# Forming the high half of a split operand on ScalarE from the residual and the gain, at eleven norms of a four-layer trunk

## The chip, the cores and the metric

The kernel runs as one program on one core of a Trainium2 chip. The metric is the device time of one execution in microseconds, the median of several runs. Five instruction queues work side by side: PE (TensorE, with its weight loads listed apart as PEld), DVE (VectorE), ACT (ScalarE), POOL (GpSimd) and SP (SyncE, which here only starts DMAs). They meet through semaphores: one engine's instruction raises a counter when it ends, and another engine's instruction waits for a count.

## The reference, cut to what matters

The trunk has four layers over a residual `h` of 264 tokens (256 of a prompt, 8 of a sample group) by 1024 features. Each layer is three steps, each with a norm in front:

```
for i in range(DEPTH):                                   # DEPTH = 4
    xn = rmsnorm(h, W['norm_mix'][i]);  h = h + mixer(xn)          # SSD, MoBA, RG-LRU, SSD
    hn = rmsnorm(h, W['norm_mlp'][i]);  h = h + square(relu(hn @ w_up)) @ w_down
    gate = sigmoid(rmsnorm(h, W['norm_ple'][i]) @ w_gate);  h = h + (p[i] @ w_proj) * gate
y = rmsnorm(h, W['norm_final'])
```

`rmsnorm(h, g)` is `h * rsqrt(mean(h*h) + eps) * g`, with `g` one factor for each feature. All is float32. That makes thirteen norms: number 3i, 3i+1 and 3i+2 in layer i, and the final one, number 12.

## The kernel before, in words

**Products in three passes.** `h` lies transposed: features on the 128 partitions, eight tiles (two form a pair, so there are four pairs, r = 0 to 3), 264 tokens along the free axis. Each float32 product is taken as three products of a shorter type: both operands are split into a high and a low half, and `project` (L565 to L567) issues high x high, high x low and low x high for each 128x128 block of weights. A weight chunk (1024 rows by 256 columns, 1 MB) is loaded by SP into one of four buffers `raw`. ACT makes its high half, `whi`, by a rounding copy of 2048 elements a partition (`split`, L1114), and DVE makes the low half, `wlo`, by a subtraction (L1941). There are two buffers of each, so ACT can begin on the chunk after next only when PE is through with the chunk that holds the buffer, and DVE follows ACT.

**The activations' split.** The rsqrt of a norm is applied after the product, so what is multiplied is `h` times the gain. For each pair r and norm n the steps are: DVE updates `h` (`add_h` at L2105 after a mixer, L2612 and L2615 in `down`, L2628 to L2636 in the gate stage); DVE writes `xg = h * colA` with two instructions of 264 elements (`gained`, L1996) and raises `s_xg`; ACT waits for `s_xg` and copies `xg` to the high half with one instruction of 528 elements (`high`, L1139), raising `s_xh`; DVE waits for `s_xh` and subtracts, `xg - high` (`low`, L2006), raising `s_xl`. The halves are `xH`, `xL`, or `pH`, `pL` at the norm ahead of the gate. POOL also waits for `s_xg`: at the norms after a mixer and after `down` it squares the pair (L1593, from `h`) and adds it to the running sum (L1595). At the norms after a gate ACT does the square (L1180) and POOL only the sum (L1637).

**The order of work around the split.** Every queue is in order and its order is written out by hand.

- `splits_out` on ACT and `evacs_out` on DVE run the stages that end in `h` (`ssd_out`, `wo`, `lru_out`, `down`). For most pairs the weight split of the turn stands ahead of `high` and `low`. In the last turn of an unrolled body (u = U - 1) it is the other way round: `high`, then the weight split; `low`, then the weight split. In `down` a pair needs four chunks, so this is so at r = 1 and r = 3; in `ssd_out` at r = 1 and r = 3; in `wo` and `lru_out` at r = 3.
- In the gate stage ACT does for each u: the sigmoid's Tanh (L1544), the weight split, `high`, the square. DVE does: the scaled copy out of the accumulator (L2628), `low` of the pair before, the gating product (L2633, which waits for the Tanh), the update of `h`, `gained`, and for r = 1, 2 the weight split; for r = 3 `low` and then the weight split.
- In `lru_out` ACT also copies out rows of the recurrent state (`lrow`, `hrow`, L1496 and L1497) after the first pair. SP stores them, and only when all stores have ended does it load the first weights of `up`.
- PE begins the stage behind a norm with the first chunk in pairs of tiles, so it needs `xL` of the last pair only late in it, and then sums the squares over partitions (`norm_sum`).
- The stages `down` of layers 1 and 2 are loops with register-held addresses; in layers 0 and 3, and in all the other stages named here, the body is written out.

Norm 0 is formed at the start from the input, and norm 12 is only scaled, not split.

Of the kernel before, what the change touches and what calls it, by code (L numbers as in the profile page):

```python
# [22 lines left out]
ALU = mybir.AluOpType  # L23
ACT = mybir.ActivationFunctionType
AX = mybir.AxisListType.X
ds = bass.ds
# [55 lines left out]
def build_trunk(nc, t_in, t_out):  # L82
    stages, total = plan()
    stage = {(s["layer"], s["name"]): s for s in stages}
    ctx = ExitStack()
    with ctx:
# [3 lines left out]
        def sem(name):  # L90
            return ctx.enter_context(nc.semaphore(name))
# [6 lines left out]
        h = sb("h", [P, KT, T])  # L98
# [9 lines left out]
        colA = sb("colA", [P, 104])  # L108
# [44 lines left out]
        xg = at("xg", [P, KT, T], x0)  # L153
        xH = at("xH", [P, KT, T], x0 + KT * TILE_B, F32R)
# [77 lines left out]
        ml, m0 = row(0, [("aH", [P, 32, T], F32R), ("aL", [P, 32, T], F32R)])  # L232
# [28 lines left out]
        s_mm = sem("s_mm")  # L261
        s_ev = sem("s_ev")
        s_xg, s_xh, s_xl = sem("s_xg"), sem("s_xh"), sem("s_xl")
        s_ssq, s_var, s_std = sem("s_ssq"), sem("s_var"), sem("s_std")
        s_stored = sem("s_stored")
        s_const, s_load, s_load2, s_tp0 = sem("s_const"), sem("s_load"), sem("s_load2"), sem("s_tp0")
# [134 lines left out]
        def split_input(n):  # L401

            return (pin["pH"], pin["pL"]) if n % 3 == 2 else (xH, xL)
# [10 lines left out]
        def gain_col(n):  # L414

            return 96 if n == 3 * DEPTH else 32 * (n % 3) + KT * (n // 3)
# [685 lines left out]
        def _(act):  # L1102
            fn = nc.scalar.activation
# [30 lines left out]
            def high(n, r):  # L1134

                if n == 3 * DEPTH:
                    return
                act.wait_ge(s_xg, r + (4 * n + 1))
                fn(split_input(n)[0][:, ds(r * 2, 2), :], xg[:, ds(r * 2, 2), :], ACT.Copy).then_inc(s_xh, 1)  # L1139

            def splits_out(st, n, after=None):

# [789 lines left out]
        def _(dve):  # L1932
# [67 lines left out]
            def low(n, r):  # L2000

                if n == 3 * DEPTH:
                    return
                hi_, lo = split_input(n)
                dve.wait_ge(s_xh, r + (4 * n + 1))
                V.tensor_tensor(lo[:, ds(r * 2, 2), :], xg[:, ds(r * 2, 2), :], hi_[:, ds(r * 2, 2), :].bitcast(F32), ALU.subtract).then_inc(s_xl, 1)  # L2006

            def late(q, k, e):
# [584 lines left out]
            def mlp_ple(i):  # L2593
# [17 lines left out]
                def down(r, p):  # L2611
                    V.tensor_tensor(ml["t1"][:], G[p][:, :, 0:T], bc(rstd[:], 2), ALU.mult).then_inc(s_ev, 1)  # L2612
                    dve.drain()
                    hr = h[:, ds(r * 2, 2), :]
                    V.tensor_tensor(hr, hr, ml["t1"][:], ALU.add)  # L2615

                def late_part(it, u):
                    if 8 * it + u in LATE_DOWN:
# [4 lines left out]
                for r in range(4):  # L2623
                    if r == 0:
                        split(st, 0, r)
                        rms(3 * i + 2)
                    dve.wait_ge(s_mm, st["g0"] + r + 1)
                    V.tensor_tensor(t1[:], G[(r + st["c0"]) % 2][:, :, 0:T], bc(rstd[:], 2), ALU.mult).then_inc(s_ev, 1)  # L2628
                    if r:
                        low(3 * i + 3, r - 1)  # L2630
                    dve.wait_ge(s_tg, 4 * i + r + 1)
                    dve.wait_ge(s_pj, 4 * i + r + 1)
                    V.scalar_tensor_tensor(t1[:], t1[:], 1.0, A[(r + 1) % 2][:, :, 0:T], ALU.add, ALU.mult).then_inc(s_pje, 1)  # L2633
                    dve.drain()
                    hr = h[:, 2 * r:2 * r + 2, :]
                    V.scalar_tensor_tensor(hr, t1[:], 0.5, hr, ALU.mult, ALU.add)  # L2636
                    gained(3 * i + 3, r)
                    if r in (1, 2):
                        split(st, 0, r)
                    if r == 3:  # L2640
                        low(3 * i + 3, r)
                        split(st, 0, r)
# [47 lines left out]
```

## Time and profile before

| | |
|---|---|
| median of 3 runs | 1838.21 us (1836.68 to 1839.57) |
| profiled execution | 1840.39 us, span 1838.6 us, granted TensorE clock 0.966 |
| PE | 1699.0 us busy (92%) |
| PEld | 1599.5 us busy (87%) |
| DVE | 1300.9 us busy (71%) |
| ACT | 979.2 us busy (53%) |
| POOL | 551.4 us busy (30%) |

A timeline row of the trace gives the start and the duration in us, the engine, the line, the operation, the output and the input, how many instructions are merged, and in brackets the idle time of the engine before it with what ended that idle time. A group row of the lines view gives the busy time in us and the mean ns of one instruction. Matmul ends are modelled; gaps of PE are read more safely from PEld.

### The profile page before, as it was taken

The page shows a single profiled execution, that of the slowest core. Times are in us where ns is not written, and L with a number is a line of the kernel's source. Part 1 is how long each engine was busy: PE and PEld are TensorE (multiplying, and loading weights), DVE is VectorE, ACT ScalarE, POOL GpSimd, SP SyncE. Part 2 cuts the span into 40 slices and gives each one's busy share as a digit, 9 for nine tenths or more (in the row PEclk, how much of TensorE's full clock was granted, in tenths as well). Part 3 has the DMA queues.
Part 4 walks back from the last instruction along what each step waited for, and adds up shares of the span by engine and source line. Part 5 has one row for each costly group of instructions (what it writes and reads, how often), then busy time and mean ns, then how long its engine had stood idle before and what let it go on. Part 6 is the DMA issues. An engine that isn't in the chain of part 4 may idle for free.

```text
span 1838.6 us, 35219 instructions
## 1 busy us (share of the span) xinstructions
PE 1699.0 (92%) x13375; PEld 1599.5 (87%) x13375; DVE 1300.9 (71%) x2622; ACT 979.2 (53%) x1768; POOL 551.4 (30%) x547
## 2 busy tenths in 40 slices
PE   7998899999999366899999979999999988999998
PEld 7998689999999233699999979999999977999997
DVE  6998978657668785455557875554789799776565
ACT  4557546755345675255435645533455665667443
POOL 2502424541221433144112124411240133355111
PEclk9999999999999687899999989999999999999999
DMA  7767378885687999665555436555457755678750
GB/s 224 217 196 257 90 216 256 257 269 202 228 287 266 370 328 411 208 205 183 180 165 162 161 118 212 182 177 167 144 162 235 239 165 166 204 254 271 241 195 25
DMA packets 292434, 390.51 MB, mean 212 GB/s; under 512 B 9162, under 2 KB 259218, under 8 KB 292198
## 3 DMA queue, kind: packets, MB, share of 16 engines
q1 hardware_dynamic: 254884, 254.90, 43.8%
q0 software_dynamic: 37232, 133.63, 21.0%
q8 instruction: 88, 1.44, 0.3%
q14 instruction: 54, 0.44, 0.1%
q10 hardware_dynamic: 176, 0.09, 0.0%
HBM read 365.96 MB, written 23.22 MB: 212 GB/s over the span
## 4 chain that ended last, share of the span: by engine, by line
PE 67%; DVE 16%; issue 5%; ACT 4%; DMA 3%; POOL 2%; DVEq 1%; POOLq 1%; ACTq 0%; SPq 0%
PE G L565 20%; PE G L566 20%; PE G L567 20%; DVE wlo L1941 4%; ACT whi L1114 2%; PE A L1050 2%; PE A L524 1%; DMA pg<-in_cache_k 1%; POOL ac L1872 1%; DVE stz L2182 1%; PE A L899 1%; DVE pg L2340 1%; DVE stx L2182 1%; DVE pg L2338 1%; DVE seg L2240 1%
## 5 line engine op out<-in xcount | busy, mean ns | idle before, releaser
L1941 DVE TENSOR_TENSOR wlo<-raw,whi 128x2048 fp32r<-128x2048 f32 x234 | 549.5, 2348 | 271.6 <-ACT whi L1114 271.3
L1114 ACT ACTIVATE whi<-raw 128x2048 fp32r<-128x2048 f32 x234 | 447.9, 1914 | 502.9 <-PE G L567 498.6
L565 PE MATMUL G<-xH,whi 128*128 128x264 f32 x2112 | 606.6, 287 | 9.6 <-DVE wlo L1941 4.9
L566 PE MATMUL G<-xH,wlo 128*128 128x264 f32 x2112 | 600.4, 284 | 0.0
L567 PE MATMUL G<-xL,whi 128*128 128x264 f32 x2112 | 600.4, 284 | 0.0
L565 PEld LDWEIGHTS G<-xH,whi 128*128 128x128 f32 x2112 | 400.1, 189 | 21.8 <-DVE wlo L1941 7.8
L566 PEld LDWEIGHTS G<-xH,wlo 128*128 128x128 f32 x2112 | 400.3, 190 | 0.1
L567 PEld LDWEIGHTS G<-xL,whi 128*128 128x128 f32 x2112 | 398.1, 189 | 0.0
L565 PE MATMUL G<-aH,whi 128*128 128x264 f32 x1024 | 292.6, 286 | 7.4 <-DVE wlo L1941 7.4
L566 PE MATMUL G<-aH,wlo 128*128 128x264 f32 x1024 | 290.9, 284 | 0.0
L567 PE MATMUL G<-aL,whi 128*128 128x264 f32 x1024 | 290.8, 284 | 0.0
L1872 POOL TENSOR_TENSOR ac<-rl 128x528 f32<-128x528 f32 x64 | 163.2, 2550 | 174.5 <-ACT rl L1509 174.4
L565 PEld LDWEIGHTS G<-aH,whi 128*128 128x128 f32 x1024 | 193.5, 189 | 10.0 <-DVE wlo L1941 8.5
L566 PEld LDWEIGHTS G<-aH,wlo 128*128 128x128 f32 x1024 | 193.6, 189 | 0.0
L567 PEld LDWEIGHTS G<-aL,whi 128*128 128x128 f32 x1024 | 192.7, 188 | 0.0
L1593 POOL TENSOR_TENSOR sums<-h 128x528 f32<-128x528 f32 x24 | 37.4, 1560 | 234.5 <-DVE xg L1996 234.5
L1352 ACT ACTIVATE pg<-pg 128x128 f32<-128x128 f32 x256 | 75.6, 297 | 39.7 <-DVE pg L2338 39.4
L2125 DVE SCALAR_TENSOR_TENSOR xbc<-T,colC,xbc 128x256 f32<-128x256 f32 x192 | 89.2, 505 | 7.5 <-ACT xbc L1205 2.3
L2601 DVE TENSOR_TENSOR aL<-ac,aH 128x528 fp32r<-128x528 f32 (+1 forms) x64 | 45.3, 708 | 60.7 <-POOL ac L1872 59.0
L565 PE MATMUL G<-yH,whi 128*128 128x264 f32 x256 | 74.1, 289 | 4.9 <-DVE yL L2297 4.7
L565 PE MATMUL G<-pH,whi 128*128 128x264 f32 x256 | 75.8, 296 | 0.0
L566 PE MATMUL G<-pH,wlo 128*128 128x264 f32 x256 | 72.7, 284 | 0.0
(487 smaller groups left out, 2892.2 us busy)
## 6 DMA issues: line engine op xcount, KB each, us to landing
raw<-in_mlp_w_up SPq DMA_DIRECT2D x64, 1024.0 KB, 5.6
raw<-in_mlp_w_down SPq DMA_DIRECT2D x64, 1024.0 KB, 5.2
raw<-in_ssd_w_in SPq DMA_DIRECT2D x48, 1024.0 KB, 5.4
pg<-in_cache_k POOLq DMA_DIRECT2D x64, 512.0 KB, 6.1
raw<-in_ssd_w_out SPq DMA_DIRECT2D x16, 1024.0 KB, 8.0
raw<-in_ple_w_gate SPq DMA_DIRECT2D x16, 1024.0 KB, 5.1
stz<-in_state_ssd POOLq DMA_DIRECT2D x28, 512.0 KB, 6.6
raw<-in_moba_w_qkv SPq DMA_DIRECT2D x12, 1024.0 KB, 9.6
```

The costliest lines, as they stand in the source:

```text
L565: mm(o, whi[u % 2][:, k, w], act_h[:, x, :], start=first, stop=False)
L566: mm(o, wlo[u % 2][:, k, w], act_h[:, x, :], start=False, stop=False)
L567: done = mm(o, whi[u % 2][:, k, w], act_l[:, x, :], start=False, stop=last)
L1050: t_ = mm(A[(u + 1) % 2][:, m, 0:T], ml["wp"][:, k, (2 * u + m) * P:(2 * u + m + 1) * P], ml["pT"][:, k, :], start=(k == 0), stop=(k == 1))
L1114: fn(whi[u % 2][:], raw[(u + 2) % 4][:], ACT.Copy).then_inc(s_hi, 1)
L1352: f = fn(pg[f"pg{j}"][:, hh, :], pg[f"pg{j}"][:, hh, :], ACT.Copy, accum_out=ms[f"sq{n % 2}"][:, j, hh:hh + 1])
L1593: gp.tensor_tensor(hh2, hr, hr, ALU.mult)
L1872: gp.tensor_tensor(ml[f"ac{b}"][:], ml[f"rl{b}"][:], ml[f"rl{b}"][:], ALU.mult).then_inc(s_ac, 1)
L1941: V.tensor_tensor(wlo[u % 2][:], raw[(u + 2) % 4][:], whi[u % 2][:].bitcast(F32), ALU.subtract).then_inc(s_lo, 1)
L2125: f = V.scalar_tensor_tensor(o, T_[:, t, k:k + SEQ], colC[:, q, ds(tile + k * CT, 1)], o, ALU.mult, ALU.add)
L2182: f = V.tensor_tensor_reduce(state[k][:, t, :], state[k][:, t, :], cB[k % 2][:, t // 2, :], 1.0, 0.0, ALU.mult, ALU.add, ys[:, t, k:k + 1])
L2601: V.tensor_tensor(aL[:, ds(r * 2, 2), :], ml[f"ac{b}"][:], aH[:, ds(r * 2, 2), :].bitcast(F32), ALU.subtract).then_inc(s_aL, 1)
```

## The change

At norms 1 to 11 ACT no longer copies `xg`. It reads `h` itself and applies the gain as the scale operand of the activation, a column of `colA`, one tile at a time: two instructions of 264 elements in the place of one of 528. It waits for the update of `h` instead of for `s_xg`: after a mixer by `s_ev`, which `add_h` raises already; after `down` and after a gate by a new counter `s_hu`, raised by the update. DVE goes on to write `xg` with the same two instructions, and `low` now waits for both `s_xh` and `s_xg`. Norm 0 keeps the copy, on one semaphore value. POOL's and ACT's squares wait as before.

```
+        s_hu = sem("s_hu")
...
-                act.wait_ge(s_xg, r + (4 * n + 1))
-                fn(split_input(n)[0][:, ds(r * 2, 2), :], xg[:, ds(r * 2, 2), :], ACT.Copy).then_inc(s_xh, 1)
+                if n == 0:
+                    act.wait_ge(s_xg, r + 1)
+                    fn(xH[:, ds(r * 2, 2), :], xg[:, ds(r * 2, 2), :], ACT.Copy).then_inc(s_xh, 1)
+                    return
+                if n % 3 == 1:
+                    act.wait_ge(s_ev, r + (stage[n // 3, ("ssd_out", "wo", "lru_out", "ssd_out")[n // 3]]["c0"] + 1))
+                else:
+                    act.wait_ge(s_hu, r + (8 * (n // 3) + 1 if n % 3 == 2 else 8 * (n // 3) - 3))
+                for t in range(2):
+                    tile = r * 2 + t
+                    f = fn(split_input(n)[0][:, ds(tile, 1), :].rearrange("p o t -> p (o t)"), h[:, ds(tile, 1), :].rearrange("p o t -> p (o t)"),
+                           ACT.Copy, scale=colA[:, ds(tile + gain_col(n), 1)])
+                f.then_inc(s_xh, 1)
...
                 dve.wait_ge(s_xh, r + (4 * n + 1))
+                dve.wait_ge(s_xg, r + (4 * n + 1))
...
-                    V.tensor_tensor(hr, hr, ml["t1"][:], ALU.add)
+                    V.tensor_tensor(hr, hr, ml["t1"][:], ALU.add).then_inc(s_hu, 1)
...
-                    V.scalar_tensor_tensor(hr, t1[:], 0.5, hr, ALU.mult, ALU.add)
+                    V.scalar_tensor_tensor(hr, t1[:], 0.5, hr, ALU.mult, ALU.add).then_inc(s_hu, 1)
```

## Rows read from the trace of the kernel before

**Rows 1.** The page: the chain that ended last, by engine.

```profile
PE 67%; DVE 16%; issue 5%; ACT 4%; DMA 3%; POOL 2%; DVEq 1%; POOLq 1%; ACTq 0%; SPq 0%
```

**Rows 2.** Waits of PE over the whole span: total us, times, longest us.

```profile
PE G L565 <- DVE wlo L1941: 12.3, 13, 1.8
```

**Rows 3.** Timelines of DVE, ACT, POOL, PEld: `down` of layer 0, pair 1.

```profile
440.26 0.71 DVE L2615 TENSOR_TENSOR h<-h,t 128x528 f32<-128x528 f32 x1
441.04 0.62 DVE L1996 TENSOR_SCALAR xg<-h,colA 128x264 f32<-128x264 f32 x2
442.38 1.00 DVE L2006 TENSOR_TENSOR pL<-xg,pH 128x528 fp32r<-128x528 f32 x1 [0.71 <-ACT pH L1139]
444.19 2.56 DVE L1941 TENSOR_TENSOR wlo<-raw,whi 128x2048 fp32r<-128x2048 f32 x1 [0.81 <-ACT whi L1114]
...
441.70 0.65 ACT L1139 ACTIVATE pH<-xg 128x528 fp32r<-128x528 f32 x1 [6.07 <-DVE xg L1996]
442.25 1.91 ACT L1114 ACTIVATE whi<-raw 128x2048 fp32r<-128x2048 f32 x1
...
441.75 1.06 POOL L1593 TENSOR_TENSOR sums<-h 128x528 f32<-128x528 f32 x1 [6.04 <-DVE xg L1996]
443.13 1.47 POOL L1595 TENSOR_TENSOR sums<-sums 128x528 f32<-128x528 f32 x1 [0.32 <-issue]
...
446.80 0.19 PEld L565 LDWEIGHTS G<-aH,whi 128*128 128x128 f32 x1 [1.79 <-DVE wlo L1941]
```

**Rows 4.** All instructions of line 1941 (min/median/max ns); timelines of `down` of layer 3, pair 1.

```profile
L1941 DVE TENSOR_TENSOR wlo<-raw,whi x234: 2272/2292/3985, 27.2 to 1814.2; 128x2048 fp32r<-128x2048 f32 x117
...
1749.83 2.54 DVE L1941 TENSOR_TENSOR wlo<-raw,whi 128x2048 fp32r<-128x2048 f32 x1 [0.81 <-ACT whi L1114]
...
1748.78 1.44 POOL L1595 TENSOR_TENSOR sums<-sums 128x528 f32<-128x528 f32 x1 [0.32 <-issue]
```

**Rows 5.** Timelines of DVE, ACT, PEld: gate stage of layer 2, pairs 0 and 1.

```profile
1304.97 0.71 DVE L2636 SCALAR_TENSOR_TENSOR h<-t,h 128x528 f32<-128x528 f32 x1
1308.17 0.70 DVE L2633 SCALAR_TENSOR_TENSOR t<-t,A 128x528 f32<-128x528 f32 x1 [0.36 <-ACT t L1544]
...
1306.42 0.65 ACT L1139 ACTIVATE xH<-xg 128x528 fp32r<-128x528 f32 x1 [2.28 <-DVE xg L1996]
1307.51 0.62 ACT L1544 ACTIVATE t<-t 128x528 f32<-128x528 f32 x1
...
1312.63 1.63 PEld L1050 LDWEIGHTS A<-pT,wp 128*128 128x128 f32 x8 [0.35 <-DVE wlo L1941]
```

**Rows 6.** Timelines of DVE, ACT, POOL, PEld: gate stage of layer 2, pair 3.

```profile
1322.73 0.71 DVE L2636 SCALAR_TENSOR_TENSOR h<-t,h 128x528 f32<-128x528 f32 x1
1324.85 0.71 DVE L2006 TENSOR_TENSOR xL<-xg,xH 128x528 fp32r<-128x528 f32 x1 [0.71 <-ACT xH L1139]
1325.48 3.42 DVE L1941 TENSOR_TENSOR wlo<-raw,whi 128x2048 fp32r<-128x2048 f32 x1
...
1321.81 1.90 ACT L1114 ACTIVATE whi<-raw 128x2048 fp32r<-128x2048 f32 x1
...
1325.43 1.32 POOL L1637 TENSOR_TENSOR sums<-sums 128x528 f32<-128x528 f32 x1 [5.60 <-ACT sums L1180]
...
1325.61 0.19 PEld L565 LDWEIGHTS G<-xH,whi 128*128 128x128 f32 x1 [0.99 <-DVE xL L2006]
```

**Rows 7.** Timelines of ACT: activations with a column as scale.

```profile
423.94 2.44 ACT L1164 ACTIVATE stx<-stx,dec 128x128 f32<-128x128 f32 x8
...
1334.31 1.09 ACT L1205 ACTIVATE xbc<-T,colE,colC 128x256 f32<-128x256 f32 x2 [3.16 <-DVE T L2116]
```

**Rows 8.** Timeline of ACT: `lru_out`, after pair 0 and pair 1.

```profile
1079.71 1.00 ACT L1496 ACTIVATE lrow<-A 11x1024 f32<-11x1024 f32 x1
...
1091.45 1.92 ACT L1114 ACTIVATE whi<-raw 128x2048 fp32r<-128x2048 f32 x1 [4.08 <-DMA raw<-in_mlp_w_up]
```

**Rows 9.** All instructions of line 1996: duration in ns, min/median/max.

```profile
L1996 DVE TENSOR_SCALAR xg<-h,colA x88: 337/356/648, 253.6 to 1795.2; 128x264 f32<-128x264 f32 x72, - x16
```

## Prediction

> **What bounds the kernel now.** I read the chain of waits first: 67% of the span on it is PE, 16% DVE and 4% ACT [rows 1]. So the change, which shortens a step between DVE and ACT, is worth something only where PE stands still for what comes out of that step. The list of PE's waits is next. The largest one inside the product stages is for a weight's low half, 12.3 us in 13 waits, none over 1.8 us [rows 2]. Then I read the timelines of all engines at each of the eleven norms, and found two kinds of place where PE stalls.
>
> The first kind is the turn in which the activations' split stands ahead of the weights' split. It is seen in the first example, where PEld idles 1.79 us at 446.80 [rows 3]. DVE updates `h` until 440.97, writes `xg` from 441.04 to 441.66; ACT copies it from 441.70, and only then, at 442.25, makes the weights' high half. DVE waits 0.71 us for ACT's copy, then 0.81 us for the weights' high half. PE stalls at eight such places (after the four mixers, and at pair 1 of the four `down` stages).
>
> The second kind is the gate stage, where DVE and ACT hand pieces to each other: at pair 0, DVE waits 0.36 us for a Tanh that stood behind ACT's copy and square, and PEld later waits 0.35 us for the weights that DVE made after it [rows 5]. At pair 3, DVE waits 0.71 us for the copy, and PEld 0.99 us for `xL` [rows 6]. This is so in three gate stages; the fourth leads to norm 12, which the change leaves alone.
>
> **The change part by part.**
>
> *ACT's price.* One copy of 528 takes 0.65 us, and the next activation starts 0.55 us after its start [rows 3]. With a column as scale, eight activations of 128 elements take 2.44 us together, 0.305 each [rows 7]. From 528 to 2048 elements the duration grows from 0.65 to 1.91 us [rows 3], 0.83 ns an element, so 136 elements more are 0.113 us: 0.42 each for 264, two let the next activation start after 0.83 us and end after some 0.92. So ACT is 0.28 us longer at each of the 44 copies, 12 us of ACT work in all. The bounds are 1.10 us for the pair (two activations of 256 with a scale and a bias column took 1.09, and 8 elements more each) [rows 7] and 0.65 us (no more than the one copy) [rows 3]. I take 0.92, which rests on the form with one column.
>
> *The eight places.* Before, ACT began 0.04 us after `xg` ended; now it begins 0.04 us after `h`, at 441.01 in place of 441.70 [rows 3]. The high half ends at 441.93 and not 442.35, and the weights' high half begins at 441.84 and not 442.25, 0.41 us earlier. By the waits that the profile names, that is 0.41 us at each place. But DVE's rows show something else in the way. The subtraction for the weights takes 2.29 us as a rule and 2.56 here [rows 3, 4], so it stood 0.27 us, to 444.46, and POOL's sum ended at 444.60. At the last of the eight it is 2.54, so it stood to 1750.08, and POOL's sum ended at 1750.22 [rows 4]. In both, DVE really began 0.14 us before POOL's recorded end, and in the six between the same 0.14 (0.13 to 0.15) comes out. `pL` fits as well: 1.00 in place of 0.71, that is, until 442.67, 0.14 before POOL's square ended at 442.81. And POOL's sum, 1.47 in place of the square's 1.06, ends 1.2 us after `pL` does (443.38), at all eight places. So the two engines take turns: square, `pL`, sum, `wlo`, each held until the one before is through. The turn starts with POOL's square, 0.09 us after `xg` ends, and the change doesn't move `xg`. The new high half is there at 441.93, after the square has begun at 441.75; so `pL` still waits until 442.67, the sum still ends at 444.60, and the weights' high half, ready at 443.8 and not 444.2, still finds the sum in its way until 444.46. What I take for the eight places is 0. They give 0.41 us each (8 x 0.41 = 3.3 us) if the turns don't decide, for which a pair under 0.7 us would be needed, to have `pL` ahead of the square.
>
> The Trainium skill (SBUF — State Buffer, "SBUF: two separate sides") states the same as a rule: GpSimd and a two-input DVE operation take one pair of ports by an exclusive lock, whichever starts first, and the other fully blocks. By that rule the sum over the eight places is 0; by the waits as listed, without it, 3.3 us.
>
> *Gate stages, pair 0.* `h` ends at 1305.68 [rows 5]. ACT now begins at 1305.72 and not 1306.42; the copies hold the queue 0.83 us, the square 0.54 (1.09 from copy to Tanh now, less 0.55), so the Tanh can begin at 1307.09 in place of 1307.51, 0.42 us earlier, and DVE's wait of 0.36 us goes. All that DVE does behind it, up to the weights' low half, moves up by as much, which covers PE's stall of 0.35 us. Gain 0.35 us. Late next is PE itself. The added wait of `low` on `s_xg` is met long before.
>
> *Gate stages, pair 3.* ACT's weight split stands ahead of the copies and ends at 1323.71, later than `h` at 1323.44 [rows 6]; the next activation starts 0.09 before that end, at 1323.62. The high half is ready at 1324.54, `low` begins at 1324.57 in place of 1324.85, so 0.28 us earlier. The square behind the copies moves up equally, and POOL's sum with it, and so the weights' subtraction that POOL holds (3.42 us). PE's stall of 0.99 us becomes 0.71. Gain 0.28 us.
>
> *The other pairs.* Where the weights' split stands ahead of `high`, ACT still begins behind its split and is 0.28 us longer, while DVE is busy with its own subtraction. That is hidden, but for one place: in `lru_out` ACT copies out `lrow` right behind the high half, with no idle time before it [rows 8]. SP stores these rows and loads the first `up` weights only then, and ACT waits 4.08 us for that load [rows 8]. So 0.28 us is added there.
>
> *Sum.* 3 x (0.35 + 0.28) = 1.9 us gained, 0.28 lost: 1.6 us. The profiled execution took 1840.39 us (span 1838.6 and 1.8 around it), 2.2 above the median of 1838.21; the difference carries over, so the median becomes 1836.6.
>
> **The rivals.**
>
> *A: the waits as listed decide.* The eight places gain 0.41 each: 1.6 + 3.3 = 4.9 us, 1833.3. For it: the profile puts DVE's 0.81 us down to ACT. Against it: the 0.14 us found at every one of the eight places.
>
> *B: slower, because DVE's `xg` and ACT's copies now read the same tile of `h` at the same moment.* Nothing in the trace shows that pair of reads. Line 1996 takes 356 ns at the median and 648 at most [rows 9], so `xg` could grow by up to 0.58 us (0.62 to 1.2). It would decide at the eight places, where the end of `xg` starts POOL's turn, 8 x 0.58 = 4.6 us, and at pairs 0 and 1 of three gates, where two of them (1.16, less the 0.36 gained) stand ahead of the weights' split: 3 x 0.8 = 2.4. With 0.28 at `lru_out` and 0.3 for the three ends of the gates gained, the end is 7 us slower, 1845. At half of it, some 2.6 us slower, 1840.8; it is slower than what can be told from no change (0.2%, 3.7 us) from about 0.38 us a pair on. Against it: while ACT works on other tensors, `xg` keeps 0.62 us [rows 3].
>
> The Trainium skill (the same page and section) says that ACT's ports are its own, and that it never waits on anyone. By that rule this rival's cost is 0; no row here shows the two on one tile.
>
> *C: it doesn't do what it says in the gates.* If the Tanh or the update of `h` finds another wait, the gains of 1.9 us go and 0.28 stays: 1838.5.
>
> **How the numbers follow.** Forecast 55%, A 22%, B 13%, C 10%. The forecast's own range is 1834.5 to 1838.5, from the spread of the runs before (1836.68 to 1839.57) and ACT's bounds (0.18 us a copy either way at seven places). The range for 8 in 10 reaches to A below and to half of B above: 1832.0 to 1841.0. Faster by over 0.2%: A and a little of the forecast, 0.26. Slower by over 0.2%: half of B and the spread of moved DMA and POOL turns in the attention and scan stages, which no row prices, 0.14. Within 0.2%: the rest, 0.60.
>
> **What would show each step right or wrong.** In the profile after, ACT's two activations should stand 0.42 us apart and start 0.04 us behind `h`. At the eight places DVE's `pL` or `xL` should have a longer duration (it starts earlier and stands), the weights' subtraction one near 3 us, and PEld's gap in `down` of layer 0 stay at 1.79; if these gaps shrink by 0.4, A is right. In the gates, DVE's 0.36 and PEld's 0.35 should be gone, and the 0.99 be 0.71. `xg` pairs should keep 0.62; if they grow, B. ACT's wait for the `up` load should begin from a `lrow` 0.28 later. The forecast is wrong if the median is below 1834.5 or above 1838.5.

## The result, and the profile after

The changed kernel takes 1841.2 us (median of 19 runs, 1836.06 to 1846.35), the kernel before 1837.62 us (19 runs beside them): a ratio of 1.0019, with a 95% interval of 1.0012 to 1.0026. So the change costs 3.6 us where 1.6 us of gain was forecast. A second comparison later gave 1.0016 (1.0005 to 1.0028). The profiled execution of the changed kernel took 1841.2 us with a span of 1839.5; the one of before had 1840.39 and 1838.6. The two spans differ by only 0.9 us, and single executions of one kernel spread over some 10 us, so the traces have to be read stage by stage.

First the steps of the prediction, in the order of its rows. The page of the changed kernel, the chain by engine and, from the list of PE's waits, the one for the weights' low half (total us, times, longest), which answer [rows 1, 2]:

```profile
PE 67%; DVE 15%; issue 6%; ACT 5%; DMA 3%; POOL 2%; DVEq 2%; POOLq 1%; ACTq 0%; SPq 0%
...
PE G L566 <- DVE wlo L1953: 12.6, 13, 1.8
```

Nothing has been gained there: 13 waits as before, 12.6 us for 12.3. (Line 565 of before is 566 here, 1941 is 1953, 1996 is 2008, 2006 is 2019, 1139 is 1149.)

The timeline at `down` of layer 0, pair 1 of the changed kernel, which answers [rows 3]:

```profile
440.41 0.71 DVE L2628 TENSOR_TENSOR h<-h,t 128x528 f32<-128x528 f32 x1
441.15 0.92 ACT L1149 ACTIVATE pH<-h,colA 128x264 fp32r<-128x264 f32 x2 [5.37 <-DVE h L2628]
441.21 0.62 DVE L2008 TENSOR_SCALAR xg<-h,colA 128x264 f32<-128x264 f32 x2
441.92 1.06 POOL L1605 TENSOR_TENSOR sums<-h 128x528 f32<-128x528 f32 x1 [6.06 <-DVE xg L2008]
441.98 1.90 ACT L1115 ACTIVATE whi<-raw 128x2048 fp32r<-128x2048 f32 x1
442.11 1.44 DVE L2019 TENSOR_TENSOR pL<-xg,pH 128x528 fp32r<-128x528 f32 x1 [0.27 <-ACT pH L1149]
443.30 1.44 POOL L1607 TENSOR_TENSOR sums<-sums 128x528 f32<-128x528 f32 x1 [0.32 <-issue]
443.91 2.98 DVE L1953 TENSOR_TENSOR wlo<-raw,whi 128x2048 fp32r<-128x2048 f32 x1 [0.36 <-ACT whi L1115]
...
446.94 0.19 PEld L566 LDWEIGHTS G<-aH,whi 128*128 128x128 f32 x1 [1.78 <-DVE wlo L1953]
```

ACT's pair takes 0.92 us and starts right behind `h`, the next activation 0.83 us after it. DVE's wait for the high half shrinks from 0.71 to 0.27 us and its wait for the weights' high half from 0.81 to 0.36, yet PE's weight load idles 1.78 us where it idled 1.79. The time reappears as duration: `pL` takes 1.44 us (1.00 before) and `wlo` 2.98 (2.56 before), where a free one takes 0.71 and 2.29. So `pL` stood until 442.84 and `wlo` until 444.60, both 0.14 us before the recorded end of POOL's instruction (442.98 and 444.74). That is the taking of turns that the prediction read out of [rows 3, 4]. The rule of the Trainium skill (SBUF — State Buffer, "SBUF: two separate sides"), by which GpSimd and a two-input DVE operation lock each other out of one pair of ports, agrees with these two durations.

The gate stage of layer 2, pair 0 (first three lines; [rows 5]) and pair 3 (the last three; [rows 6]), timeline of the changed kernel:

```profile
1306.79 0.63 ACT L1192 ACTIVATE sums<-h 128x528 f32<-128x528 f32 x1
1307.33 0.63 ACT L1556 ACTIVATE t<-t 128x528 f32<-128x528 f32 x1
1307.99 0.70 DVE L2646 SCALAR_TENSOR_TENSOR t<-t,A 128x528 f32<-128x528 f32 x1
...
1323.66 0.90 ACT L1149 ACTIVATE xH<-h,colA 128x264 fp32r<-128x264 f32 x2
1324.60 0.71 DVE L2019 TENSOR_TENSOR xL<-xg,xH 128x528 fp32r<-128x528 f32 x1 [0.39 <-ACT xH L1149]
1325.36 0.19 PEld L566 LDWEIGHTS G<-xH,whi 128*128 128x128 f32 x1 [0.68 <-DVE xL L2019]
```

DVE's wait of 0.36 us for the Tanh is gone, and so is PE's of 0.35; at pair 3 PE's weight load idles 0.68 us and not 0.99. From the starts of the same matmuls in both traces the three gate stages gained 0.95, 0.50 and 0.51 us, 2.0 us in all. In layers 1 and 2 that is 0.20 us at pair 0 and 0.30 us at pair 3: where the weight load no longer waits 0.35 us, the matmuls come only 0.20 us earlier. Why layer 0 gained more is told at `e1_dve_side` below.

All instructions of line 2008 (min, median and max of the duration in ns; [rows 9]) and ACT in `lru_out` ([rows 8]):

```profile
L2008 DVE TENSOR_SCALAR xg<-h,colA x88: 338/356/648, 253.9 to 1794.3; 128x264 f32<-128x264 f32 x72, - x16
...
1080.23 1.00 ACT L1508 ACTIVATE lrow<-A 11x1024 f32<-11x1024 f32 x1
...
1091.79 1.92 ACT L1115 ACTIVATE whi<-raw 128x2048 fp32r<-128x2048 f32 x1 [3.89 <-DMA raw<-in_mlp_w_up]
```

DVE's scaled copies did not slow down beside ACT's on the same tile: 356 ns as before. The rule of the same page, that ACT's ports are its own, agrees. The stage around `lrow` took 74.05 us on PE, 74.08 before, so the 0.28 us set down for it is not to be seen.

So locally the traces hold most of what was forecast. The loss sits elsewhere. From each trace the starts of the same PE matmuls give the length of stages; they are worked out from the rows and given in us, each column from the trace of its kernel (the times on the left are those of the first profile of before; `before 2` is a second profile of it, `change 2` one of the changed kernel, the others are experiments below):

```
stretch (profile of before)       before  before 2  change  change 2     f1      f2      f3
 509.1- 526.3 gate, layer 0        17.24   17.24    16.29    16.28    16.29   16.28   17.22
 605.9- 761.0 attention           155.15  154.40   156.40   154.35   154.54  153.78  156.51
 884.6- 889.2 up, layer 1           4.57    4.57     4.92     4.92     4.93    4.92    4.58
 992.5-1008.6 gate, layer 1        16.18   16.19    15.69    15.67    15.68   16.25   16.20
1345.6-1382.7 layer 3, product     37.12   34.74    37.15    37.13    34.74   34.73   37.16
1382.7-1457.9 the next stretch     75.14   75.70    75.14    75.14    75.71   75.73   75.14
1457.9-1520.9 layer 3, scan        63.08   61.88    62.68    64.65    61.25   60.71   61.93
1828.9-1831.1 last norm sum         2.21    2.70     3.81     2.70     2.17    2.17    3.28
```

The stretch from 1345.6 takes 37.1 us or 34.7, nothing between. Why is seen in windows of the trace: time, then busy us (and instructions) of PE, PEld, DVE, ACT and POOL, the granted clock, DMA share and GB/s. First the changed kernel, then the second profile of the kernel before, in which the same matmuls come 1.4 us earlier:

```profile
1341.00:1346.00 5.00, 5.00 (x58) 4.83 (x56) 4.33 (x13) 1.11 (x4) 0.00 (x0) 1.00 0.68 210
1346.00:1350.00 4.00, 4.00 (x22) 4.00 (x21) 2.80 (x3) 2.26 (x4) 0.00 (x0) 0.57 0.01 4
1350.00:1354.00 4.00, 4.00 (x35) 4.00 (x35) 3.05 (x8) 0.28 (x1) 0.73 (x3) 1.00 0.80 244
```

```profile
1341.00:1346.00 5.00, 5.00 (x57) 4.83 (x56) 3.21 (x11) 2.41 (x4) 0.00 (x0) 1.00 0.62 202
1346.00:1350.00 4.00, 4.00 (x35) 4.00 (x34) 3.85 (x6) 0.84 (x3) 0.00 (x0) 1.00 0.16 22
```

In the slow case the trace shows 22 instructions of PE and not 35 in four microseconds, at a granted clock of 0.57 on the mean (the lower of the two levels, 1.2 GHz, for most of it). PE is shown busy throughout in both. What it did just before is in its timeline, the changed kernel first, then again the second profile of before:

```profile
1343.91 2.15 PE L525 MATMUL A<-ident,cst 24*128 24x24 f32 x32
...
1346.64 0.42 PE L567 MATMUL G<-xH,wlo 128*128 128x264 f32 x1
```

```profile
1342.49 2.15 PE L524 MATMUL A<-ident,cst 24*128 24x24 f32 x32
1344.58 0.39 PE L565 MATMUL G<-xH,whi 128*128 128x264 f32 x1
1344.81 0.28 PE L566 MATMUL G<-xH,wlo 128*128 128x264 f32 x1
```

In both a run of 32 transposes of 24x24, for layer 3's convolution state, stands ahead; only in one the clock falls behind it. The matmuls behind it take 0.42 us at the lower clock and 0.28 at the full one. Each trace also holds the instants at which the granted level changed (in the first profile of before it falls at 1346.33 us); within an execution they all lie on one even grid, so the next instant at which the level could change can be told even where it did not. The theory that came of this, though only after eight of the runs below, is P: **whether the clock falls there depends on where the transposes stand against the next such instant, and the gates' savings move the kernel from one place to the other.** Its rivals were that the loss is local, in VectorE's added wait (S), in ScalarE's longer pair (A) or in the new operations as a whole (L), or that it is the spread of executions (N). The texts of the first four runs have P's forerunner G: the changed order lowers the clock somewhere.

One thing must be said of the texts that follow. They measure this place from "layer 3's first matmul". That name is wrong: it is the 24th of those 32 transposes (1345.59 us in the first profile of before), and the matmul behind the run starts 0.64 us after it. The numbers are right as measured. In what follows the fast place is that of a trace in which the clock stayed there, the slow place that of one in which it fell.

### The profile page after: what moved, and what is told of

Same layout as the page of the kernel before. It is cut to its first block, busy times and chain, and to the rows that moved or that the text cites. A ratio compares the mean times of both kernels' runs of the same rounds, so it can differ in the third digit from the quotient of the medians.

```text
span 1839.5 us, 35335 instructions
## 1 busy us (share of the span) xinstructions
PE 1706.1 (93%) x13375; PEld 1602.6 (87%) x13375; DVE 1313.0 (71%) x2622; ACT 990.0 (54%) x1812; POOL 554.8 (30%) x547
## 3 DMA queue, kind: packets, MB, share of 16 engines
q8 instruction: 88, 1.44, 0.3%
## 4 chain that ended last, share of the span: by engine, by line
PE 67%; DVE 15%; issue 6%; ACT 5%; DMA 3%; POOL 2%; DVEq 2%; POOLq 1%; ACTq 0%; SPq 0%
PE G L566 20%; PE G L567 20%; PE G L568 20%; DVE wlo L1953 4%; ACT whi L1115 2%; PE A L1051 2%; PE A L525 1%; POOL ac L1884 1%; DMA pg<-in_cache_k 1%; PE A L900 1%; DVE seg L2253 1%; POOLq L1785 1%; DVE stz L2195 1%; DVE stx L2195 1%; DVEq L2264 1%
```

## The experiments

Unless said otherwise a ratio is to the kernel before on the same chip, with its 95% interval.

**Parts of the change.** VectorE's side alone, `e1_dve_side`:

```diff
+                dve.wait_ge(s_xg, r + (4 * n + 1))
...
-                    V.tensor_tensor(hr, hr, ml["t1"][:], ALU.add)
+                    V.tensor_tensor(hr, hr, ml["t1"][:], ALU.add).then_inc(s_hu, 1)
...
-                    V.scalar_tensor_tensor(hr, t1[:], 0.5, hr, ALU.mult, ALU.add)
+                    V.scalar_tensor_tensor(hr, t1[:], 0.5, hr, ALU.mult, ALU.add).then_inc(s_hu, 1)
```

> The kernel before with VectorE's side of the change alone: the two updates of h also count up the new semaphore (nobody waits on it) and `low` waits for the scaled copy as well as for the high part; ScalarE still copies xg in one instruction after the scaled copy. Theory S (VectorE's side costs): the 48 added VectorE instructions stand ahead of `low` and cost some 0.05 to 0.1 us each where the chain runs through them, so most of the +3.6 us is here: ratio 1.0015 to 1.002. Theory G (the granted clock: the changed order of ScalarE's work lowers TensorE's clock in the scans and the attention, by rows of after 136.7 us at the low level against 125.8): nothing of it is here, ratio 1.000 +- 0.0005 at an unchanged clock. Theory A (44 more ScalarE instructions cost): ratio 1.000 also.

Measured: 0.9992 (0.9982 to 1.0002). S falls as the cause of the loss. But the traces show that VectorE's side moves 0.35 us from one place to another. DVE at `up` of layer 1, first the second profile of before, then this kernel:

```profile
880.74 1.62 DVE L2057 SCALAR_TENSOR_TENSOR sums<-sums 128x8 f32<-128x8 f32 x7
```

```profile
882.28 0.90 DVE L2059 SCALAR_TENSOR_TENSOR sums<-sums 128x8 f32<-128x8 f32 x4
883.60 0.65 DVE L2059 SCALAR_TENSOR_TENSOR sums<-sums 128x8 f32<-128x8 f32 x3 [0.42 <-issue]
```

A run of equal instructions is cut by 0.42 us in which DVE waits for nothing that the profile shows, and PE's stretch there is 4.92 us long in place of 4.57. All traces with the added wait at n mod 3 = 1 have 4.91 to 4.93 there; those without (before, e2, e3, f3, b5) have 4.56 to 4.58. Before, a gap of the same size stands ahead of `xg` at pair 3 of layer 0's gate stage; with VectorE's side alone it is gone from there. DVE in the first profile of before, then in e1:

```profile
522.64 0.63 DVE L1996 TENSOR_SCALAR xg<-h,colA 128x264 f32<-128x264 f32 x2 [0.43 <-issue]
```

```profile
520.11 0.62 DVE L1997 TENSOR_SCALAR xg<-h,colA 128x264 f32<-128x264 f32 x2
```

That gate stage takes 16.91 us in e1 and 17.24 before, although ACT does nothing new in e1. So about 0.33 of the 0.95 us that the change gained in layer 0 is this gap, and not ACT's earlier start; at `up` of layer 1 it is paid back. It is the place of the gap in DVE's stream of instructions that the 48 added ones have moved; why there is a gap is not shown.

ScalarE's second instruction alone, `e2_two_copies`:

```diff
-                fn(split_input(n)[0][:, ds(r * 2, 2), :], xg[:, ds(r * 2, 2), :], ACT.Copy).then_inc(s_xh, 1)
+                for t in range(2):
+                    tile = r * 2 + t
+                    f = fn(split_input(n)[0][:, ds(tile, 1), :].rearrange("p o t -> p (o t)"),
+                           xg[:, ds(tile, 1), :].rearrange("p o t -> p (o t)"), ACT.Copy)
+                f.then_inc(s_xh, 1)
```

> The kernel before with the high part copied from xg by two ScalarE instructions of 264 columns at every norm, still after the scaled copy: the price of ScalarE's second instruction and nothing that starts earlier. Theory A (ScalarE's longer pair costs): +0.28 us on each of the turns where the chain runs through the high part (eight places, the gates, lru_out), 12 to 16 of them, +3 to +4.5 us, ratio 1.0017 to 1.0025. Theory G (only the clock, and that by which PE work is bunched): ratio between 1.000 and 1.0025, and whatever it is, the mean granted clock says the same, 0.001 of clock for about 1.1 to 1.9 us. Theory S: ratio 1.000 to 1.001 (some of the pair's length is hidden).

Measured: 1.0000 (0.9991 to 1.0009). A's 3 us or more are not there. But the run tests only a part of A, as ACT's timeline in its gate stage of layer 2 shows:

```profile
1309.40 0.74 ACT L1141 ACTIVATE xH<-xg 128x264 fp32r<-128x264 f32 x2 [2.28 <-DVE xg L1999]
1310.05 0.63 ACT L1183 ACTIVATE sums<-h 128x528 f32<-128x528 f32 x1
```

This pair, which has no scale, takes 0.74 us and lets the next activation start after 0.65: 0.1 us more than the one copy, not 0.28. The pair with a scale at the old start is in e5, below.

The change by kinds of norm, `e3_gates_only` (the old path unless the norm is a gate's) and, with `n % 3 == 0` in the condition, `e4_eight_only`. In these two, and in e6 and f2 below, `low` has its added wait only where ACT has its new path:

```diff
-                if n == 0:
+                if n == 0 or n % 3 != 0:
```

> The change at the three gate norms alone (n = 3, 6, 9); the eight norms after a mixer and ahead of `gate`/`up` as before, and the added wait of `low` only where the change is. By the prediction's terms -0.35 x 3 - 0.28 x 3 + 0.28 = -1.6 us, ratio 0.9991. Theory S: the same less 12 of the 48 waits' cost, about 0.9995 to 1.0000. Theory G, if it is the gates' shift that moves the clock in the mixers behind them: ratio 1.001 to 1.002 with a clock of about 0.963; if not, 0.9991 at the clock of before. Theory A: the same -1.6.

> The change at the eight norms after a mixer and ahead of `down` alone (n mod 3 = 1 or 2); the gate norms as before. By the prediction's terms 0 us (VectorE and GpSimd take turns there), ratio 1.000. Theory S: 32 of the 44 turns carry the added wait, +2.5 us or more, ratio 1.0014. Theory A: 32 of the longer pairs, +0.28 where the chain runs through them, +1 to +2 us, ratio 1.0005 to 1.001. Theory G: the loss is in the clock of the stages behind, +3 us or more with a clock of 0.963 if these norms carry it, nothing if the gates do.

Measured: e3 1.0000 (0.9989 to 1.0010), e4 0.9991 (0.9978 to 1.0003). Neither part carries the loss by itself. e4 fits the forecast of 0 for the eight places, but its interval (4.0 us faster to 0.6 slower) would allow the 3.3 us of rival A as well; it is the traces that decide there. In e3 the gates' savings are in the trace, and its stretch from 1345.6 takes 37.16 us; in e4 it takes 34.73.

**Is it real, and do the parts act together?** The change and the kernel before once more, `c1_change_again` and `c2_before_again`, without an edit:

> The changed kernel itself, a second time. Its parts gave 1.000 (gates alone) and 0.9991 (the other eight alone), so by their sum the whole should be at 0.999 to 1.000; the first comparison had 1.0019. Theory I (the parts act together): 1.0015 to 1.0025 again, granted clock 0.963. Theory N (executions spread by more than the interval of one comparison tells): 1.000 +- 0.001 and a clock of 0.965.

> The kernel before, handed in as if it were a change: what a comparison gives where nothing differs. Theory N: its ratio lies up to 0.001 away from 1, and its profile shows another sum at the low clock than the 125.8 us of the first, as far off as the 136.7 us of the changed kernel. Theory I: 1.000 +- 0.0005 and 124 to 128 us at the low clock.

Measured: 1.0016 (1.0005 to 1.0028) and 0.9997 (0.9985 to 1.0009). The loss is real. The mean granted clock over the timed runs is 0.963 for the change (both times) and 0.966 for the kernel before (both times).

The new operation at the old start, `e5_h_after_xg`:

```diff
-                if n % 3 == 1:
...
-                else:
-                    act.wait_ge(s_hu, r + (8 * (n // 3) + 1 if n % 3 == 2 else 8 * (n // 3) - 3))
+                act.wait_ge(s_xg, r + (4 * n + 1))
```

> The changed kernel with ScalarE's pair waiting for the scaled copy xg again: the operation is the new one (two instructions from h with a column as scale), its start the old one. What it gains by starting earlier is gone (gate places +0.35 and +0.28), and its longer duration is on the path. Theory D (the operation costs): slower than the whole change or like it, 1.0015 to 1.003. Theory E (the earlier start costs, by moving GpSimd and the weights' split or by VectorE and ScalarE reading h at once): like the kernel with two copies, 1.000 +- 0.0007.

Measured: 1.0017 (1.0004 to 1.0030), the same as the change, which at first spoke for D. It is another loss of the same size. Its mean clock is 0.965, not 0.963, its stretch from 1345.6 takes 34.73 us, and the largest part of its local cost lies in the gates, as this timeline of its gate stage in layer 2 shows:

```profile
1313.42 0.70 DVE L2643 SCALAR_TENSOR_TENSOR t<-t,A 128x528 f32<-128x528 f32 x1 [0.36 <-ACT t L1553]
...
1317.90 0.19 PEld L1051 LDWEIGHTS A<-pT,wp 128*128 128x128 f32 x1 [0.67 <-DVE wlo L1950]
...
1331.20 0.19 PEld L566 LDWEIGHTS G<-xH,whi 128*128 128x128 f32 x1 [1.29 <-DVE xL L2016]
```

PE's 0.35 of [rows 5] has become 0.67 and its 0.99 of [rows 6] 1.29: the longer pair costs 0.30 to 0.32 us, near the 0.28 that the prediction set down, when nothing starts earlier. The three gate stages are 0.25, 0.65 and 0.62 us longer than before. Another 0.35 us each comes at pair 1 of `down` in layers 1 and 2, where PE's weight load waits 2.37 and 2.36 us for 2.02, and 0.35 at `up` of layer 1, which e1 has as well. That makes some 2.6 us, inside the interval of 0.7 to 5.5 us that the ratio gives. So the operation does cost when it starts late; it is the earlier start that pays for it in the change.

The change without n mod 3 = 2, `e6_mixers_and_gates`:

```diff
+                if n == 0 or n % 3 == 2:
```

> The change at the norms n mod 3 = 1 (after a mixer) and 0 (gates), the old path at n mod 3 = 2 (ahead of `down`, where the high part goes to another pair of buffers). Theory I: it shows which pair acts together: 1.0015 or more if it is mixers with gates, 1.000 if the third kind is needed. By the prediction's terms -1.6 us, 0.9991, whichever of the eight are in. Theory N: 0.999 to 1.000.

Measured: 1.0002 (0.9991 to 1.0013). No pair of kinds is singled out by it. Theory P was formed here, from ten traces.

**Delays.** If the place decides, added work must be able to make the kernel faster. The delay is idempotent: in one gate stage the projection of turn 2 is written over itself with the same values. `d2_delay_behind` writes it three times in all (as shown), `d4_delay_two` five times, `b5_before_delayed` six times in the kernel before; `d0_delay_ahead` is d2 in layer 0 (`i == 0`), ahead of the attention:

```diff
-                    for m in range(2):
+                    for m in [0, 1] * (3 if i == 2 and u == 2 else 1):
```

> The changed kernel with eight more matmuls of 264 columns on TensorE in layer 2's `gate` (the projection of turn 2 is written three times over itself, the same values): about +0.98 us of pure delay, by their 0.12 us apart, just ahead of the norm n = 9. Theory P (place in time): the three layers up to the attention leave every profile so far at nearly the same place against the instants at which TensorE's granted clock can change, and what follows depends on that place alone: where layer 3's first matmul lies 0.74 to 1.36 us ahead of such an instant its clock falls there and the stretch to 1382 us takes 37.15 us (the changed kernel, its gates-only and mixers-and-gates versions, one of two profiles of before), where it lies 0.01 to 0.64 us ahead it takes 34.74. The change's savings of 0.5 to 1 us between moved the kernel into the slow place. So the delay moves it back: 0.0 to 0.2 us ahead of the instant, 34.74 us in that stretch, and the whole goes from 1.0016 - 1.0019 to 0.999 - 1.0005, faster by adding work. Theory L (the loss is local, in the new operations): 1.0016 + 0.0005 = 1.002 to 1.0025.

> The changed kernel with the same eight extra matmuls in layer 0's `gate`, ahead of the attention, about +0.98 us. Theory P: the attention's stage, with its many low stretches, sets the place again, so behind it nothing differs from the changed kernel: layer 3's first matmul still 1.0 to 1.4 us ahead of an instant, 37.15 us in that stretch, ratio 1.0015 to 1.0025. If the attention does not set it, the stretch comes out at 34.74 as in the other delay. Theory L: 1.002 to 1.0025.

> The changed kernel with sixteen extra matmuls in layer 2's `gate`, about +1.96 us. Theory P: layer 3's first matmul comes to a place that no profile has shown; the stretch takes 34.74 or 37.15, nothing between, and the last stages follow it. Ratio 0.9995 to 1.003. Theory L: 1.0016 + 0.0011, 1.0025 to 1.003.

> The kernel before with twenty extra matmuls in layer 2's `gate`, about +2.44 us. Theory P: that puts layer 3's first matmul where the changed kernel has it, 1.0 to 1.7 us ahead of an instant: 37.15 us in that stretch, more low time in layer 3's scan and at the end, so 2.44 + 1.9 and some 1 to 3 us more, ratio 1.0025 to 1.004. Theory L (a delay is a delay): 1.0013 +- 0.0006.

Measured: d2 1.0038 (1.0025 to 1.0051), d0 1.0036 (1.0023 to 1.0050), d4 1.0041 (1.0028 to 1.0054), b5 1.0065 (1.0051 to 1.0079). All four lie above what P forecast for them, and above L's figures too, because the delay was mis-sized. The group of these matmuls, the changed kernel first, then d2:

```profile
1311.00 3.72 PE L1051 MATMUL A<-pT,wp 128*128 128x264 f32 x16
```

```profile
1312.65 7.28 PE L1051 MATMUL A<-pT,wp 128*128 128x264 f32 x32
```

These matmuls are plain f32 and stand as two instructions each in the trace; one takes 0.44 us and not the product's 0.12, so eight cost 3.55 us and not 0.98, sixteen 7.1, twenty 8.9. With these delays the marked transpose came 0.79 us (d2), 0.83 (d4), 1.09 (d0) and 1.91 (b5) ahead of an instant, all in the slow place, and the stretch took 37.10 to 37.15 us in all four. So d2 and d0 say only that a delay which leads to the same place costs itself, as L would have it too: 3.55 us and the change's 3 to 3.5 make 1.0036 to 1.0038. d4 is some 2.8 us below its own such sum, which neither theory explains. In d0 the attention did set the place again, as P said: behind it the next instant is 1.26 us ahead, and 1.18 and 1.34 in the two traces of the change. b5 is nearer to a test: its delay of 8.9 us alone would be 1.0048, just below the interval; the rest, 3 us (0.5 to 5.6 by the interval), is of the size that the slow place costs.

The delays that were sized right, and two savings taken back. `f1_short_delay` has two more matmuls, as shown; `f3_before_short_delay`, made from the kernel before, has six, with `(0, 0, 0, 1, 1)`:

```diff
-                    for m in range(2):
+                    for m in ((0, 0, 1) if i == 2 and u == 2 else (0, 1)):
```

> The changed kernel with two more plain matmuls in layer 2's `gate` (turn 2's first projection block written twice over itself): the eight of an earlier run cost 3.55 us, so two cost 0.89. Theory P (place in time): layer 3's first matmul, 1.0 to 1.4 us ahead of an instant at which the granted clock can change in the changed kernel, comes to 0.15 to 0.5 us ahead: the stretch to 1382 us takes 34.74 instead of 37.15 us (the next one 0.57 more), layer 3's scan about 61.5 instead of 63.5, the last transposes 2.2 to 2.7 instead of 2.7 to 3.8, together some 4 us less for 0.89 us more: ratio 0.9995 to 1.0005. Theory L (the loss is local, in the new operations): 1.0018 + 0.0005, 1.002 to 1.0025, and 37.15 us in that stretch.

> The kernel before with six more plain matmuls in layer 2's `gate`, 2.66 us by the earlier runs' 0.444 each. Theory P: layer 3's first matmul goes from 0.3 to 0.75 us ahead of an instant to about 1.1 to 1.5 ahead of the next one but for what lies between: the place of the changed kernel, 37.15 us in the stretch, 2.66 + 1.86 and 1 to 3 us more in layer 3's scan and at the end: ratio 1.0025 to 1.004. Theory L: 1.0015 +- 0.0005 and 34.74 us in the stretch.

`f2_without_two_gates` takes the old path at the gates of layers 1 and 2:

```diff
-                if n == 0:
+                if n == 0 or n in (6, 9):
```

> The changed kernel with the old path at the gate norms n = 6 and n = 9 alone, the two behind the attention where the change saved 0.5 and 0.3 us in the traces. Theory P: without these savings layer 3's first matmul lies where the kernel before has it, 0.0 to 0.64 us ahead of an instant: 34.74 us in that stretch; taking two savings back makes the kernel faster, ratio 0.999 to 1.0003. Theory L: the savings go, the loss stays, 1.0018 + 0.0004 = 1.0015 to 1.0025.

Measured: **f1 0.9995 (0.9986 to 1.0004)**, with 0.89 us of work added to a kernel that stood at 1.0016 to 1.0019. **f2 0.9989 (0.9980 to 0.9998)**, 1834.81 us, with two of the change's three savings taken back: the lowest ratio of the study, though e1 and e4 are not told apart from it. f3 1.0023 (1.0014 to 1.0032), just under the 1.0025 that P asked for and with L's 1.0015 inside its interval, so it decides nothing. L falls by f1, which holds all of the change and 0.89 us more, and by f2; A falls with it, as f1 has all the longer pairs. The windows of f1, in which the same matmuls come 0.9 us earlier than in the changed kernel, and of f3, where they come 3.2 us later:

```profile
1346.00:1350.00 4.00, 4.00 (x35) 4.00 (x34) 3.64 (x5) 1.35 (x4) 0.00 (x0) 1.00 0.05 6
```

```profile
1350.00:1354.00 4.00, 4.00 (x22) 4.00 (x22) 3.54 (x5) 1.45 (x4) 0.00 (x0) 0.58 0.02 3
```

f1's clock does not fall (35 instructions), f3's does (22), and the stretches are 34.74 and 37.16 us.

**All traces together.** The place in us from the 24th transpose to the next instant, sorted, and the lengths of three stretches:

```
kernel (profile)        place   from 1345.6   scan    last norm sum
e2 two copies            0.01      34.73      60.83      2.17
f2 without two gates     0.04      34.73      60.71      2.17
f1 short delay           0.24      34.74      61.25      2.17
before, second           0.34      34.74      61.88      2.70
e1 VectorE's side        0.34      34.75      61.43      2.21
e4 eight only            0.35      34.73      61.25      2.18
e5 h after xg            0.64      34.73      63.84      3.81
before, first            0.74      37.12      63.08      2.21
d2                       0.79      37.12      64.25      2.69
d4                       0.83      37.10      64.63      2.69
e6 mixers and gates      1.00      37.19      65.05      3.07
change, second           1.04      37.13      64.65      2.70
d0                       1.09      37.10      61.35      2.69
change, first            1.16      37.15      62.68      3.81
f3                       1.35      37.16      61.93      3.28
e3 gates only            1.36      37.16      61.72      2.99
b5                       1.91      37.15      61.23      2.23
```

The run of transposes ends 0.64 us after the 24th, by the start of the next matmul. In seven of seven traces in which the instant came before or at its end, the clock stayed; in ten of ten in which the whole run lay ahead of the instant, by 0.10 us or more, it fell. The timed runs agree: the mean granted clock over them is 0.9649 to 0.9662 for the kernels whose traces lie in the fast place, and for the kernel before, and 0.9625 to 0.9644 for the eight whose traces all lie in the slow one.

How a saving can decide the place is seen further ahead. Where the attention begins, the time to the next instant is anything from 0.32 to 3.15 us. Where it ends, it is 0.86 to 1.60 us in all 17 traces: the attention runs at the low clock for 82 to 99 us in pieces and ends nearly in step with the grid. From there to the transposes the traces of the change are 0.5 us shorter than the second profile of before (1.0 saved in two gate stages, 0.35 lost at `up`, some 0.2 lost where the clock falls near 1063 us). With what the attention leaves, that brings the place from 0.34 to 1.04 and 1.16. The clock falls twice on this way, near 1063 and 1247 us; against the second profile of before that moved the place by 0.4 us at most in 15 traces, but by 1.0 in e5, and in f2 by 1.3 one way and 1.6 the other. So f2's place is not the work of the two gates alone.

## Why the prediction was wrong

*ACT's price*: right. 0.92 us was forecast for the pair, and 0.83 to the next start; both were measured, and [rows 7] was a good basis.

*The eight places, 0*: right, in the traces (1.78 us for 1.79, and 12.6 us for 12.3 over the 13 waits). The turns of DVE and POOL decide; rival A falls.

*Gate stages, 3 x 0.63 us*: right in the mechanism, and the sum came near by luck. ACT's earlier start gave some 0.6 us in layer 0 and 0.5 in layers 1 and 2, 1.6 in all and not 1.9; pair 0 was sized too large, 0.20 us in layers 1 and 2 where 0.35 was taken from the wait of the weight load. The 2.0 us measured hold the 0.33 us of DVE's gap, which has nothing to do with ACT.

*`lru_out`, 0.28 us lost*: not seen; PE's stretch there kept its 74.05 us.

*Missing*: DVE's gap, moved by its 48 more instructions from layer 0's gate (0.33 us gained) to `up` of layer 1 (0.35 lost). Together the local sum is 2.0 - 0.35, some 1.6 us gained: the forecast's number, but not by its terms.

*The step that failed is the sum: "the difference carries over, so the median becomes 1836.6".* It takes 1.6 us off the median as if all other stages kept their length, and has no term for the granted clock. They did not keep it: the mean clock of the timed runs fell from 0.966 to 0.963, and in the traces the savings of layers 1 and 2, 0.5 us each, moved layer 3's transposes to the slow side of the next instant of the granted clock. The price of that by experiment is f1 against the change: 0.0021 to 0.0024 of 1837 us, 3.9 to 4.4, and the 0.89 us that f1 adds: 4.8 to 5.3 us, known to about 2 us by the intervals. With 1.6 us gained that is +3.2 to +3.7, and +2.9 and +3.6 were measured. This is no second proof: it says the same as f1's own time, 0.9 us below before where 0.7 was due. By the lengths of stages the seven fast traces and the ten slow ones differ by 1.82 us in the two stretches from 1345.6, 1.46 in layer 3's scan and 0.35 in the last norm sum, 3.6 in all. Only the first of these goes with the place in every trace: the scan takes 61.2 to 61.9 us in four slow traces and 63.84 in the fast e5. So 1.8 us of the price are shown to come from this one fall, and how the rest divides is not.

The prediction set "the spread of moved DMA and POOL turns in the attention and scan stages, which no row prices", together with half of B, at a chance of 0.14 of being slower by over 0.2%. By the ratio the time stayed, just, in the band within 0.2% that it gave 0.60, though 1841.2 us lies outside its own range. The mean clock moved with the time, and that sentence does not name the clock. What hints at it was in the trace of before: its first profile is itself in the slow place, with a fall of the clock at 1346.33 us, only 0.10 us after the end of the transposes. But which side the median of the kernel before stands on can't be told from one trace: of its two profiles one is slow and one fast.

*Rival B*, the nearest in its number (1840.8 at half of it), is false: `xg` kept 356 ns. By its own terms it would pass 3.7 us from 0.34 us a pair on and not 0.38, which changes nothing here. *Rival C* is false as well, since the gains came.

What stays open: e3 and e6 have the slow stretch in their trace and yet are at 1.0000 and 1.0002, some 3 us below what the account gives; their intervals reach up to 1.8 and 2.4 us above before. d4 is 2.8 us below it as well. One trace shows the place of one execution, and how the timed runs of each kernel divide between the two places isn't shown beyond their mean clock. Nor is what the clock wants to see in order to stay.

## What to carry to other kernels

Where the granted clock falls in some stages, a sum of local savings holds only as far as the next of them: look in the trace at each fall, what ran ahead of it and how near it lies to not falling. When a change does what it should in every row and the time is longer, add a short delay of known length on the path (size it from a row of the same operation); if that makes the kernel faster, the loss is one of place and not of the new operation. Take the profile of the kernel before twice, as one trace shows only one of two cases.

## What the runs showed of the hardware that was not expected

- The clock fell with no idle time of PE in the rows around: 5.00 of 5.00 us busy ahead, behind 32 transposes of 24x24 in 2.15 us. The Trainium skill (TensorE: Matmul & The Clock Gate, "HAM oscillation — how this bites in real kernels") explains the falls of its own case by waits that leave the array idle. Here the measurement decides: what stood ahead of the fall was a run of small transposes and no wait, and whether it fell went with the place of that run in 17 of 17 traces.
- The same page, section `Part 1: The HAM clock gate (the "warmup" mystery)`, states that what the gate looks at runs freely and does not start anew with a kernel. The traces agree: where the attention begins, the time to the next instant is anything from 0.32 to 3.15 us. They show more: a stage with many low pieces, the attention, brings the executions nearly into step with the grid (0.86 to 1.60 us where it ends), so that a place behind it depends on the kernel and no longer on chance alone.
- The last norm sum, 24 matmuls of one column, takes 2.19 us at the full clock and 3.52 where the clock fell 0.34 us after it began. PE's timeline of f1, then of the changed kernel:

```profile
1822.86 2.19 PE L1095 MATMUL A<-ones,sums 128*128 128x1 f32 x24 [1.82 <-ACT sums L1192]
```

```profile
1827.45 3.52 PE L1095 MATMUL A<-ones,sums 128*128 128x1 f32 x24 [1.82 <-ACT sums L1192]
```

- ScalarE's copy with a column as scale and VectorE's scaled copy read one tile of `h` at the same moment, and both kept their durations (0.92 and 0.62 us a pair).
